# The last two chunks of a K/V projection interleaved step by step, with the next mixer's input written behind them

### Which function is being tuned?

```python
# after mixer A
cmp_p, sel_p, win_p = kv_side(xp, ...)        # modulate(rmsnorm(x)) @ w_in: six 128-column chunks
cmp_s, sel_s, win_s = kv_side(xs, ...)
# compression of the cmp branch and of the paged cache
def compress(rows, pos, w1, w2):
    blk = rows.reshape(n, l // CMP_BLOCK, CMP_BLOCK, 2, N_KV_HEADS, HEAD_DIM) + pos[None, None, :, :, None, :]
    hid = jax.nn.silu(jnp.einsum('ncbkgd,kbdh->nckgh', blk, w1))
    return jnp.einsum('nckgh,khd->nckgd', hid, w2)
past_cmp = cache_cmp_kv[page_table].reshape(...)   # 64 pages of 128 tokens
# mixer B
shift, scale, gate = ada_params(c, w_ada, b_ada, 3)
h = modulate(x, g, shift, scale)                   # the second mixer's input
q, z, gl = jnp.split(h @ w_in, ...)                # gl: gates of the three branches
# out: y = rmsnorm(x), all K/V rows, window states
```

### What was edited?

The fifth and sixth chunks are multiplied together: step k of the fifth, then step k - 1 of the sixth, each of the latter signalling `kv_step`. ScalarE writes chunk c of the second mixer's input when the sixth K/V chunk's step c is done, and VectorE its low part. The decode columns of that input are kept in `SS` (`KEPT`) and written after the last step. The raw and high slots of the weights of chunks 3 and 4 are laid out anew, so that `w1` can be loaded in two halves. The gate weights are loaded before the K/V rows are stored, the first two stages' cache pages are issued while the modulation runs (ScalarE's between chunks 5 and 6), and the position products are done in two halves of 32, one ahead of the gate product and one behind it. ScalarE turns its part of the first pages before the keys are split. Nothing of the computation is left out.

```diff
-        KV_SLOTS = {0: (QTf, QTRf, 0, 1), 1: (WR, WRR, 0, 2), 2: (WR, WRR, 1, 3), 3: (WR, WRR, 4, 6), 4: (WR, WRR, 5, 7), 5: (WR, WRR, 1, 3)}
+        KV_SLOTS = {0: (QTf, QTRf, 0, 1), 1: (WR, WRR, 0, 2), 2: (WR, WRR, 1, 3), 3: (WR, WRR, 4, 5), 4: (WR, WRR, 6, 7), 5: (WR, WRR, 1, 3)}
+        KEPT = SS[:, 0:NC * DEC].rearrange("p (c n) -> p c n", c=NC)
         def compression_pages(eng, part, st, numbers):
             if st == 0:
-                eng.wait_ge(sem("mod_dec"), 3)
+                eng.wait_ge(sem("dec_kept"), 1)
...
# GpSimd
-            splits(N_GL, N_B0 + 1)
-            for st in range(6):
+            splits(N_GL, N_GL + 1)
+            for st in range(2):
+                compression_pages(pool, 1, st, cm_numbers)
+            splits(N_B0, N_B0 + 1)
+            for st in range(2, 6):
                 compression_pages(pool, 1, st, cm_numbers)
...
# SyncE (loads and stores)
-            sp.wait_ge(*done(N_KV + 4))
-            sp.dma_start(WR[:, 4096:8192], t["w1"]).then_inc(sem("w1_in"), 16)
+            sp.wait_ge(sem("w_full0"), loaded(N_KV + 4))
+            sp.dma_start(slot(N_GL % 2), t["w_gl"]).then_inc(sem("w_full0"), 16)
             sp.dma_start(W2, t["w2"]).then_inc(sem("w2_in"), 16)
+            sp.wait_ge(*done(N_KV + 3))
+            sp.dma_start(WR[:, 4096:6144], t["w1"][:, 0:2048]).then_inc(sem("w1_in"), 16)
+            sp.wait_ge(sem("lin_ev"), L_KV + 4)
... stores of rows 0 to 3
+            for st in range(2):
+                compression_pages(sp, 0, st, cm_numbers)
+            sp.wait_ge(*done(N_KV + 4))
+            sp.dma_start(WR[:, 6144:8192], t["w1"][:, 2048:4096]).then_inc(sem("w2_in"), 16)
+            sp.wait_ge(sem("lin_ev"), L_KV + 6)
... stores of rows 4 and 5
-            weights(N_GL, t["w_gl"])
             weights(N_B0, t["w_b"][1])
-            for st in range(6):
+            for st in range(2, 6):
                 compression_pages(sp, 0, st, cm_numbers)
...
# TensorE
-            for k in range(2, 6):
+            for k in range(2, 4):
                 pe.wait_ge(sem("lin_ev"), L_KV + k - 1)
                 product(k % 2, N_KV + k, None, kv_parts(k))
+            def last_two():
+                def step_of(n, k):
+                    for a in range(3):
+                        cols = slice(a * THIRD, (a + 1) * THIRD)
+                        last = three_passes(PS[:, 3 * (n % 2) + a, 0:THIRD], kv_parts(n), HTR[:, k, cols], XTR[:, k, cols], k)
+                    return last
+                pe.wait_ge(sem("w_split"), 2 * (N_KV + 4) + 2)
+                pe.wait_ge(sem("lin_ev"), L_KV + 3)
+                step_of(4, 0)
+                for k in range(1, NC):
+                    last = step_of(4, k)
+                    if k == NC - 1:
+                        last.then_inc(sem("lin_mm"), 1)
+                    if k == 1:
+                        pe.wait_ge(sem("w_split"), 2 * (N_KV + 5) + 2)
+                        pe.wait_ge(sem("lin_ev"), L_KV + 4)
+                    step_of(5, k - 1).then_inc(sem("kv_step"), 1)
+                step_of(5, NC - 1).then_inc(sem("lin_mm"), 1)
+            def position(k, bank):
+                for b in range(16):
+                    last = pe.matmul(PS[:, bank, 0:1], W1[:, k, b, :], VEC[:, V_POS + 16 * k + b:V_POS + 16 * k + b + 1],
+                                     start=(b == 0), stop=(b == 15))
+                last.then_inc(sem("pc_mm"), 1)
+            last_two()
+            pe.wait_ge(sem("w1_in"), 16)
+            position(0, 7)
             pe.wait_ge(sem("lin_ev"), L_KV + 6)
             turn_values(PB[:, 2, :])
+            product(0, N_GL, 3)
             pe.wait_ge(sem("vt_ev"), 4)
             turn_values(QTf[:, 0:TOK])
-            ... the position products of both k, bank 3
-            product(0, N_GL, 3)
+            pe.wait_ge(sem("w2_in"), 32)
+            position(1, 3)
             pe.wait_ge(sem("lin_ev"), L_GL + 1)
... gate transposes, into bank 7
# ScalarE
+            act.wait_ge(sem("b_ag"), 1)
+            for c in range(NC):
+                if c < NC - 1:
+                    act.wait_ge(sem("kv_step"), c + 1)
+                else:
+                    act.wait_ge(sem("lin_mm"), L_KV + 6)
+                modulate_chunk("b", 2, c, c, 3 * NC + c, 0, SEQ)
+                if c == 5:
+                    compression_pages(act, 2, 0, cm_numbers)
+            compression_pages(act, 2, 1, cm_numbers)
...
-            act.wait_ge(sem("lin_mm"), L_KV + 6)
-            modulate("b", 2, 3 * NC)
...
+            turned(0)
             act.wait_ge(sem("mod_t"), 4 * NC)
             act.wait_ge(sem("lin_ev"), L_KV + 3)
             high_keys("sel")
# VectorE
+            kv_out(0)
+            step(dve.tensor_tensor(KEPT, MT[dec], AG[:, 2, :, 1:NTOK1], ALU.mult))
+            dve.tensor_tensor(KEPT, KEPT, ADA[:, ADA0["b"]:ADA0["b"] + NC, 1:NTOK1], ALU.add).then_inc(sem("dec_kept"), 1)
+            for k in range(1, 4):
+                kv_out(k)
+            dve.wait_ge(sem("lin_ev"), L_KV + 3)
+            new_keys(1, K_RAW["sel"])
+            for c in range(6):
+                low(3 * NC + c, c, 0, SEQ)
+            kv_out(4)
+            kv_out(5)
+            dve.wait_ge(sem("dec_kept"), 1)
+            step(dve.tensor_copy(HTR[dec], KEPT))
+            dve.tensor_tensor(XTR[dec], KEPT, HTR[dec], ALU.subtract).then_inc(sem("mod_dec"), 1)
+            low(3 * NC + 6, 6, 0, SEQ)
+            low(3 * NC + 7, 7, 0, SEQ)
...
-            modulate("b", 2, 3 * NC)
```

More of the change, by code:

```diff
@@ L930, in _ @@
             weights_kv(5, 7)
-            sp.wait_ge(*done(N_KV + 4))
-            sp.dma_start(WR[:, 4096:8192], t["w1"]).then_inc(sem("w1_in"), 16)
+            sp.wait_ge(sem("w_full0"), loaded(N_KV + 4))
+            sp.dma_start(slot(N_GL % 2), t["w_gl"]).then_inc(sem("w_full0"), 16)
             sp.dma_start(W2, t["w2"]).then_inc(sem("w2_in"), 16)
-            sp.wait_ge(sem("lin_ev"), L_KV + 6)
-            sp.dma_start(t["o_kv"][2], KDs[:, 2, :]).then_inc(sem("kv_stored"), 16)
-            sp.dma_start(t["o_kv"][4], KDs[:, 3, :]).then_inc(sem("kv_stored"), 16)
+            sp.wait_ge(*done(N_KV + 3))
+            sp.dma_start(WR[:, 4096:6144], t["w1"][:, 0:2048]).then_inc(sem("w1_in"), 16)
+            sp.wait_ge(sem("lin_ev"), L_KV + 4)
             sp.dma_start(t["o_kv"][0], PB[:, 0, :]).then_inc(sem("kv_stored"), 16)
             sp.dma_start(t["o_kv"][1], PB[:, 1, :]).then_inc(sem("kv_stored"), 16)
+            sp.dma_start(t["o_kv"][2], KDs[:, 2, :]).then_inc(sem("kv_stored"), 16)
             sp.dma_start(t["o_kv"][3], PB[:, 2, :]).then_inc(sem("kv_stored"), 16)
+            for st in range(2):
[3 more added lines that the diff above has]
+            sp.wait_ge(sem("lin_ev"), L_KV + 6)
+            sp.dma_start(t["o_kv"][4], KDs[:, 3, :]).then_inc(sem("kv_stored"), 16)
             sp.dma_start(t["o_kv"][5], QTf[:, 0:TOK]).then_inc(sem("kv_stored"), 16)
-            weights(N_GL, t["w_gl"])
             weights(N_B0, t["w_b"][1])
-            for st in range(6):
+            for st in range(2, 6):
                 compression_pages(sp, 0, st, cm_numbers)
@@ L1399, in _ @@
             pe.wait_ge(sem("vt_ev"), 4)
             turn_values(QTf[:, 0:TOK])
[L1402 to L1408, removed]
-            pe.wait_ge(sem("vt_ev"), 6)
@@ L1411, in _ @@
-            product(0, N_GL, 3)
[L1412 to L1416, removed]
+            pe.wait_ge(sem("w2_in"), 32)
+            position(1, 3)
+            pe.wait_ge(sem("lin_ev"), L_GL + 1)
@@ L1417, in _ @@
+            pe.wait_ge(sem("pc_ev"), 2)
+            for i in range(QB):
+                last = pe.transpose(PS[:, 7, i * 3 * H:(i + 1) * 3 * H], GL[0:3 * H, i * P:(i + 1) * P], CST[0:3 * H, C_ID:C_ID + 3 * H])
+            pe.transpose(PS[0:DEC, 7, 8 * 3 * H:9 * 3 * H], GL[0:3 * H, SEQ:TOK], CST[0:3 * H, C_ID:C_ID + 3 * H])\
+              .then_inc(sem("gl_tr"), 1)
+            pe.wait_ge(sem("vt_ev"), 6)
             pe.wait_ge(sem("gl_ev"), 2)
@@ L1708, in _ @@
                 modulate_chunk("kv", 1, c, NC + c, 2 * NC + c, 2 * THIRD, SEQ, "x_spilled_last")
+            act.wait_ge(sem("b_ag"), 1)
[8 more added lines that the diff above has]
+            compression_pages(act, 2, 1, cm_numbers)
             act.wait_ge(sem("vt"), 2)
             act.activation(VT[:, 0, :, :].rearrange("p b n -> p (b n)"), PSf[:, 2048:3072], ACT.Copy).then_inc(sem("vt_ev"), 1)
-            act.wait_ge(sem("vt"), 3)
-            act.activation(VT[:, 1, :, :].rearrange("p b n -> p (b n)"), PSf[:, 2048:3072], ACT.Copy).then_inc(sem("vt_ev"), 1)
-            act.wait_ge(sem("lin_mm"), L_KV + 6)
-            modulate("b", 2, 3 * NC)
[L1715 to L1721, removed]
             def turned(st):
@@ L1727, in turned @@
                 turned_pages(act, lambda out, in_: act.activation(out, in_, ACT.Copy), st, 0, 8).then_inc(sem("cm_turn_a"), 1)
+            turned(0)
+            act.wait_ge(sem("mod_t"), 4 * NC)
+            act.wait_ge(sem("lin_ev"), L_KV + 3)
```

(35 more changed lines are left out.)

### What does the profiler show before the change?

How to read it: one execution, slowest core, us unless ns; L and a number is a source line. 1 busy time by engine, 2 the same in 40 slices (tenths; PEclk the granted TensorE clock), 3 DMA queues, 4 the chain that set the end, 5 groups by cost and what they waited for, 6 DMA issues and landing times.

```text
span 1689.4 us, 31857 instructions
## 1 busy us (share of the span) xinstructions
PE 1587.8 (94%) x11936; PEld 1428.0 (85%) x11936; DVE 937.2 (55%) x2397; ACT 613.8 (36%) x1356; POOL 483.9 (29%) x294
## 2 busy tenths in 40 slices
PE   3599999999799998899999999999999999997997
PEld 1588888887699997798898988988889888886897
DVE  2745555555646335564665646657466574677556
ACT  2433333333215233224434344343443434443113
POOL 0322422223921414373122111221112211158671
PEclk9799999999899978999999999999999999998999
DMA  9323233332612044410120221201010010132732
GB/s 330 106 87 113 94 107 107 117 121 88 247 48 88 21 166 124 113 38 23 36 56 23 60 55 36 80 24 42 23 31 30 30 41 23 27 102 77 255 148 100
DMA packets 82594, 145.16 MB, mean 86 GB/s; under 512 B 19170, under 2 KB 54146, under 8 KB 82274
## 3 DMA queue, kind: packets, MB, share of 16 engines
q1 hardware_dynamic: 69210, 128.64, 23.3%
q10 hardware_dynamic: 10288, 8.46, 1.6%
q0 software_dynamic: 2944, 6.04, 1.3%
HBM read 128.96 MB, written 19.35 MB: 88 GB/s over the span
## 4 chain that ended last, share of the span: by engine, by line
PE 88%; DVE 5%; issue 2%; ACT 2%; DMA 2%; SPq 0%; ACTq 0%; DVEq 0%
PE PS L1036 16%; PE PS L1038 16%; PE PS L1037 15%; PE PS L1311 11%; PE PS L1324 11%; PE PS L1291 5%; PE PS L1292 4%; PE PS L1430 2%; PE PS L1301 2%; DMA WR<-sw_v 1%; PE PS L1253 1%; PE PS L1320 1%; PE PS L1406 1%; DMA MT<-causal 1%; PE PS L1273 1%
## 5 line engine op out<-in xcount | busy, mean ns | idle before, releaser
L1036 PE MATMUL PS<-HT_r,WR_r 128*128 128x344 f32 x1344 | 447.4, 333 | 15.0 <-DVE XT_r L1853 14.4
L1038 PE MATMUL PS<-HT_r,WR_r 128*128 128x344 f32 x1344 | 432.7, 322 | 0.0
L1037 PE MATMUL PS<-XT_r,WR_r 128*128 128x344 f32 x1344 | 432.3, 322 | 0.0
L669 POOL TENSOR_TENSOR WR_r<-WR,ONE 128x1024 fp32r<-128x1024 f32 x60 | 118.0, 1967 | 1030.2 <-DMA WR<-w_b 597.9
L1655 ACT ACTIVATE PB<-PB,NM 128x257 f32<-128x257 f32 (+9 forms) x384 | 248.8, 650 | 165.8 <-DVE NM L2057 165.5
L1036 PEld LDWEIGHTS PS<-HT_r,WR_r 128*128 128x128 f32 x1344 | 256.4, 191 | 17.2 <-issue 16.5
L1037 PEld LDWEIGHTS PS<-XT_r,WR_r 128*128 128x128 f32 x1344 | 256.1, 191 | 0.0
L1038 PEld LDWEIGHTS PS<-HT_r,WR_r 128*128 128x128 f32 x1344 | 255.6, 190 | 0.0
L2070 DVE COPY PT<-PS 128x256 f32<-128x256 f32 (+2 forms) x192 | 121.6, 634 | 213.2 <-PE PS L1311 212.0
L1311 PE MATMUL PS<-CST,PB 128*128 128x128 f32 (+1 forms) x1360 | 227.7, 287 | 1.0 <-ACT PT L1663 0.9
L1324 PE MATMUL PS<-PT,VT 128*64 128x128 f32 x2592 | 206.2, 288 | 7.2 <-DVE SS L2110 3.4
(11 more groups left out here) (311 smaller groups left out, 2394.4 us busy)
## 6 DMA issues: line engine op xcount, KB each, us to landing
WR<-w_ada SPq DMA_DIRECT2D x64, 512.0 KB, 5.5
WR<-w_b SPq DMA_DIRECT2D x32, 512.0 KB, 3.3
WR<-w_a SPq DMA_DIRECT2D x17, 512.0 KB, 4.8
STR<-scratch SPq DMA_DIRECT2D x128, 48.0 KB, 1.9
XT<-x SPq DMA_DIRECT2D x8, 516.0 KB, 9.0
HT<-x SPq DMA_DIRECT2D x8, 516.0 KB, 7.5
HT<-x_mid SPq DMA_DIRECT2D x8, 516.0 KB, 5.5
STR<-scratch SPq DMA_DIRECT2D x128, 32.0 KB, 1.9
```

Of the source, the lines that this page charges most:

```text
L669: pool.tensor_tensor(high_r, raw, ONE[:, 0:1].unsqueeze(2).to_broadcast([P, NC, P]), ALU.mult).then_inc(sem("w_split"), 1)
L1036: pe.matmul(out, hw[:, k, :], high, start=(k == 0), stop=False)
L1037: pe.matmul(out, hw[:, k, :], low, start=False, stop=False)
L1038: return pe.matmul(out, lw[:, k, :], high, start=False, stop=(k == NC - 1))
```

### How fast was the old version?

| what | before |
|---|---|
| time, median of 3 runs | 1691.05 us (1690.84 to 1695.44) |
| span of the profiled execution | 1689.4 us |
| TensorE busy | 1587.8 us (94%) |
| VectorE busy | 937.2 us (55%) |
| ScalarE busy | 613.8 us (36%) |
| GpSimd busy | 483.9 us (29%) |
| chain that ended last | TensorE 88%, VectorE 5%, issue 2%, ScalarE 2%, DMA 2% |

### What did the forecast say?

TensorE was taken to bound the kernel. Terms from the chunks' end at 611.5 us put the first layer at 636 to 646 instead of 653.28; 13 us were taken to reach the end, giving 1678 us, range 1671 to 1687.

### Did it help?

Change in run time: -0.93%.

The changed kernel takes 1676.87 us (median of 4 runs, 1672.85 to 1681.01) against 1692.68 us for the kernel before (median of 4 runs on the same chip, 1690.84 to 1695.44): a ratio of 0.9907, 95% interval 0.9884 to 0.9931, or 15.8 us less.

What follows compares the result with a forecast made beforehand.

Steps and rivals of the forecast that it cites:

- The start of the gate product near 617 us instead of 632 us: Behind the last K/V chunks: with the input written during their multiplication, the gate product (72 matmuls) starts about 15 us earlier.
- Idle time, half clock and page turn as three losses: TensorE idling behind 612 us, 13.44 us of position products at clock 0.50, first layer waiting for ScalarE's 2.80 us page turn.
- Both engines keep up with the steps: Last two chunks: a step takes about 2.7 us, ScalarE needs twice 1.2, VectorE 2.1; only page issues (4 us) interfere.
- The terms of the sum: From the chunks' end at 611.5 us, products, turnings and gate transposes add up to the first layer's start at 636 to 646.
- Chunks' end 611.5 us: Starting point of the sum: the last K/V chunks end at 611.5 us.
- First half of the position products 3.4 to 6.7 us: Ahead of the gate product: half of the products' 13.44 us, or half of that again at full clock.
- Gate product 11 to 15 us: Between the two halves of position products: 72 matmuls, 10.8 us at full clock, estimated at 11 to 15 us.
- First layer at 636 to 646 us: Start of the compression's first layer, the end of the sum, against 653.28 us in the kernel before.
- VectorE's turn of the first pages: In the compression: still behind the gates, it may hold the second half of the first layer for 1 to 3 us.
- The 13 us taken for the end: Part of the first layer's earlier start that was taken to reach the end of the kernel: 13 us.
- ScalarE's turn leaves the chain: Before the first layer: ScalarE's turn of the first pages is ready by about 622 us and no longer delays it.
- The way to the other side: Page issues hold input chunks 6 and 7, clock drops to 0.50 twice, halving product speeds: 1694 us; slower was given 0.05.

### Why was the prediction right: a wait with two ends, and only one of them in the sum?

The forecast was 1678 us, within 1671 to 1687 us, and the changed kernel took 1676.87 us. The sum was right; of the reasons behind it one was missing and two counted for too much.

**The main cause.** The gate product used to start 19.1 us behind the last K/V chunk and now starts 4.3 us behind it. These 14.8 us are the shortening of the stage (40.5 to 25.4 us from the chunks to the compression's first layer) and nearly all of the 15.8 us between the medians. Two rows of work lay behind the chunks' end: the second mixer's input (eight chunks at 2.2 us on ScalarE, and behind them ScalarE's page issues, turn and key split), and the gate weights (six stores, load, split). In the kernel before, GpSimd's last pass over these weights (start, length) ended 0.8 us before the product's start at 631.90 us:

```profile
627.91 3.22 POOL L671 TENSOR_TENSOR WR_r<-WR,WR_r 128x1024 fp32r<-128x1024 f32 x1
```

The change takes both rows out. With the input put back behind the chunks alone, the stretch was 40.7 us and the ratio to the kernel before 0.9994 (0.9975 to 1.0013); with the gate weights put back alone, 40.8 us and 1.0007 (0.9988 to 1.0027). Each takes the whole gain away, so the parts don't add up: both are needed. The sizes are not those of one part alone. With the input late, ScalarE's row also held 9.1 us of page issues that the change had put there. With the weights late, their load took 12.0 us instead of 6.4 us. And no run undoes only the splitting of the 64 position products into a half ahead of the gate product and a half behind it.

**The start of the gate product near 617 us instead of 632 us: right by time, half right by reason.** It started at 618.7 us. The reason given was that the input is written during the last two chunks, and that is needed. But the step left out the load of the gate weights, which the diff moved ahead of the stores and which the prediction never mentions. In the changed kernel they were split by 593.2 us, 25 us ahead of the product; as far as the prediction goes, that was luck. With those weights in their old place the product started 20.4 us behind the chunks although the input's last part was begun 14.3 us earlier.

**Idle time, half clock and page turn as three losses: overcounted.** The prediction named the idle time behind the chunks, the 13.4 us of position products at half clock and the late page turn. The last two gave nothing by themselves. With the input late but the products at full clock (7.3 us) and the pages early the time was that of before. With the products out of the wait and the weights early, but the input late, the kernel before gained 2.6 us of stretch (ratio 0.9982, 0.9965 to 0.9999). At half clock the products had filled a wait that was there anyway; only with the wait gone does their shortening, from 13.4 to 7.3 us, show in the stretch. With page loads and turn in their old places, 25.7 us of stretch and a ratio of 0.9921 (0.9891 to 0.9951) remained; the difference to the changed kernel is 0.3 us in the stretch, and in the times it can't be told from none.

**Both engines keep up with the steps: right, and taking the chunks together is what makes it so.** A step of both chunks lasts 2.8 us, ScalarE needs 2.2 us for its part. With the chunks one after the other a step lasts 1.4 us, ScalarE falls behind, and the stretch was 30.3 us instead of 25.4 us (ratio 0.9955, 0.9937 to 0.9974). A part of that may be VectorE's: it evicted the last chunk behind the late input's low parts, and TensorE waited 3.8 us for it.

**The terms of the sum.** The sum added up the stage from the chunks' end on. Chunks' end 611.5 us: 614.4 us, of which 1.6 us are the run's and 1.3 us a chunk end misread from the trace of the kernel before (612.8 us). First half of the position products 3.4 to 6.7 us: 3.6 us. Turning of values 1.5 us, twice: 0.9 and 1.0 us. Gate product 11 to 15 us: 12.9 us. Second half: 3.7 us. Gate transposes and their waits 3 us: 3.5 us. First layer at 636 to 646 us (its own terms give 635.3 to 645.9): 639.8 us. VectorE's turn of the first pages, expected to hold the second half of the first layer for 1 to 3 us, did not hold it: the trace has no wait of TensorE within that layer. The 13 us taken for the end were 2 us short of the 15.1 us of the stage: they are near the middle of the predicted range for the first layer, and the stage came out nearer to the early end.

**ScalarE's turn leaves the chain: wrong in its consequence.** The turn was done at 628.5 us, not 622 us, as eight page issues (5.3 us) and the value copy stood before it; and ScalarE did not leave. Its key split and VectorE's low keys behind it now end at 636.2 us, and the gates wait for them. TensorE loses 0.9 us there.

**The way to the other side.** It was that page issues hold the input, that the one-column products drop the clock twice, and that the gate product and the first layer run at half speed. The issues held chunks 6 and 7 by 3.9 us as said, but the gate product takes its steps in order and never met them. The clock did fall twice: to 0.53 for the first 3.6 us of the gate product, and to 0.50 from 636.3 us, behind the second half of the products, to some 642 us, over the gate transposes and the first layer's start. Neither fall took anything from the gain: the gate product took 12.9 us, where it had taken 14.0 us in the kernel before, and the first layer had begun at 0.50 there too (653.3 to 656.0 us).

### What carries over to other kernels?

Before an input is made ready earlier, list everything that the waiting instruction needs: here its weights had become ready 0.8 us before its start, and with either row of work put back the whole gain was gone. A slow piece of work that fills a wait is no cost until the wait is gone, so neither its busy time nor its clock should be booked as a gain of its own. Where a helper engine must follow TensorE step by step, make TensorE's step at least as long as the helper's, for instance by taking two products together.

### What did the runs show of the hardware that was not expected?

The clock fell although TensorE never idled. In the changed kernel 32 one-column matmuls ran from 614.25 us for 3.6 us at full clock, right behind the chunks; then nine transposes and the gate product followed without a gap, and from 618.7 to 622.3 us the granted clock was 0.53 on average, close to the lower of the two levels (1.2 and 2.4 GHz), with TensorE busy for all 3.60 us. Busy time in the records alone did not keep the clock up. Behind the second 32 such matmuls, which ran from 632.57 us at full clock too, the granted clock was 0.50 again from 636.3 us on, this time with TensorE idle for about half of the next 3.5 us.

VectorE's two subtractions for the low keys took 1205 and 1218 ns in the kernel before and 2331 and 3257 ns in the changed one, where GpSimd splits weights from 629.93 to 635.11 us beside it; in the kernel before with the products moved behind and the gate weights early, where no split ran beside them, they took 1216 and 1219 ns. The Trainium skill, "SBUF — State Buffer", section "SBUF: two separate sides", says that VectorE with two SBUF inputs and GpSimd take turns on one pair of ports, held for a whole instruction. The trace agrees in direction: the two subtractions took 1.9 and 2.7 times as long, and GpSimd's second pass took 3.2 us instead of 2.4 us.

The load of the gate weights (512 KB) took 6.4 us in the kernel before with the position products moved behind, and 12.0 us in the changed kernel with that load put back behind the stores, where 1 MB of other weights and page loads were moved beside it. The DMA engines were full during both (share 1.01 at 358 GB/s and 0.97 at 322 GB/s), so a full set of engines alone doesn't give the longer time. Which of the transfers beside the load made it longer stays open.
